# RWKV recurrence: the last join of the triangular inverse gives way to two solves by 64-token halves

## What was changed

The join to 128 (X2, T2, their copies, and `TF`) is left out. The right side is solved in two halves of 64 tokens: F, the half that comes first in the direction of the scan, by its 64x64 inverse (step first); its solution, through the block of A between the halves, is added onto the second half S of the right side, still in PSUM (step cross); then S is solved by its own inverse (step second). TT is kept for each direction, and T is not updated at level 1. The order of a round is rewritten: turn1 now stands ahead of right. Semaphore names and a memset are cut from the diff.

```diff
--- before.py
+++ after.py
@@ -2853,9 +2853,10 @@
     END, K8, K9 = UNITS - 1, NTA - 2, NTA - 1
     BY_TILE = [(h + 4 * (g ^ turn), g) for turn in range(2) for h in range(HN // 2) for g in range(2)]
 
-    PERIOD = (("inv_in", 0), ("keep", -1), ("right", -1), ("X2", -1), ("right_out", -1), ("X2_out", -1), ("tri_in", 1), ("turn1", 2), ("solve0", 1), ("solve1", 1), ("y_var", 1),
-              ("T2", -1), ("turn1_out", 2), ("T2_out", -1), ("y_silu", 1), ("y_root", 1), ("turn0", 2), ("X0", 0), ("X0_out", 0), ("u", -1), ("turn0_out", 2),
-              ("pairs0", 2), ("T0", 0), ("solve2", 1), ("pairs1", 2), ("u_out", -1), ("pairs0_out", 2), ("load_in", 3), ("y_load", 0), ("pairs2", 2),
+
+    PERIOD = (("inv_in", 0), ("turn1", 2), ("right", -1), ("turn1_out", 2), ("turn0", 2), ("first_in", -1), ("tri_in", 1), ("solve0", 1), ("solve1", 1), ("y_var", 1),
+              ("first", -1), ("X0", 0), ("first_out", -1), ("X0_out", 0), ("cross", -1), ("turn0_out", 2), ("cross_out", -1), ("T0", 0), ("y_silu", 1), ("y_root", 1),
+              ("pairs0", 2), ("second", -1), ("solve2", 1), ("pairs1", 2), ("second_out", -1), ("pairs0_out", 2), ("load_in", 3), ("y_load", 0), ("pairs2", 2),
               ("T0_out", 0), ("out", -1), ("pairs1_out", 2), ("solve3", 1), ("pairs3", 2), ("pairs2_out", 2), ("y_scale", 1), ("X1", 0),
               ("m", -1), ("sums", 3), ("flip", 1), ("inv_out", 1), ("pairs3_out", 2), ("X1_out", 0), ("before", 3), ("load_v", 2), ("scale", 0), ("out_out", -1), ("sums_out", 3),
               ("m_out", -1), ("y_end", 1), ("y_load_z", 0), ("y_center", 0), ("y_square", 0), ("y_bonus", 0), ("T1", 0), ("late", 3), ("late_out", 3), ("gain", 3), ("T1_out", 0),
@@ -2866,8 +2867,8 @@
     ENDING = tuple(p for p in PERIOD[:sums_at] if p[0] not in LATER) + PERIOD[sums_at:sums_at + 1]
     ENDING += tuple(p for p in PERIOD if p[0] in LATER) + PERIOD[sums_at + 1:]
     FINAL = (("y_load", K8), ("y_load_z", K8), ("y_load_z", K9), ("y_var", K8 - 1), ("y_center", K8), ("y_bonus", K8), ("y_bonus", K9),
-             ("keep", END), ("right", END), ("X2", END), ("right_out", END), ("X2_out", END), ("T2", END), ("T2_out", END),
-             ("y_silu", K8 - 1), ("y_root", K8 - 1), ("y_scale", K8 - 1), ("y_end", K8 - 1), ("u", END), ("u_out", END),
+             ("right", END), ("first_in", END), ("first", END), ("first_out", END), ("cross", END), ("cross_out", END),
+             ("y_silu", K8 - 1), ("y_root", K8 - 1), ("second", END), ("second_out", END), ("y_scale", K8 - 1), ("y_end", K8 - 1),
              ("y_square", K8), ("y_silu", K8), ("y_silu", K9), ("y_var", K8), ("out", END), ("out_out", END), ("y_root", K8), ("y_scale", K8), ("y_load", K9), ("y_end", K8),
              ("y_center", K9), ("y_square", K9), ("y_var", K9), ("y_root", K9), ("y_scale", K9), ("y_end", K9))
 
...
@@ -2930,8 +2931,7 @@
         T0 = sb("T0", [P, 2, HN, HD])
         TT0 = sb("TT0", [P, 2, HN, HD])
         T = sb("T", [P, HN, HD])
-        TT = sb("TT", [P, HN, HD])
-        TF = sb("TF", [P, 2, HN, P])
+        TT = sb("TT", [P, 2, HN, HD])
         X = sb("X", [P, HN, HD])
         M = sb("M", [P, 2, 4, P])
         Mc = sb("Mc", [P, 2, 4, P])
@@ -3129,7 +3129,7 @@
                     lv = int(what[1])
                     if lv == 0:
                         pe.wait_ge((s.t_in_f, s.t_in_b)[d], (i + 1) * (4 * DMA))
-                        wait(pe, s.tf_last, n)
+                        wait(pe, s.tt_out, n * (NL - 1))
                     else:
                         pe.wait_ge(s.tt_out, n * (NL - 1) + lv)
                     for h, g in BY_TILE:
@@ -3141,22 +3141,12 @@
                     if lv:
                         pe.wait_ge(s.tt_out, n * (NL - 1) + lv)
                     pe.wait_ge(s.x_out, n * (NL - 1) + lv + 1)
+                    turned = lambda h, g: TT[halves[g], d, h, :] if lv else TT0[halves[g], d, h, :]
+                    if lv == 0:
+                        for h, g in BY_TILE:
+                            pe.matmul(C(T_ps[halves[g]], h), turned(h, g), X[halves[g], h, :], start=True, stop=True)
                     for h, g in BY_TILE:
-                        turned = TT[halves[g], h, :] if lv else TT0[halves[g], d, h, :]
-                        pe.matmul(C(T_ps[halves[g]], h), turned, X[halves[g], h, :], start=True, stop=True)
-                    for h, g in BY_TILE:
-                        turned = TT[halves[g], h, :] if lv else TT0[halves[g], d, h, :]
-                        op = pe.matmul(C(TT_ps[halves[g]], h), X[halves[g], h, :], turned, start=True, stop=True)
-                    op.then_inc(s.t_mm, 1)
-                if what == "X2":
-                    pe.wait_ge(s.tt_out, n * (NL - 1) + NL - 1)
-                    for h in range(HN):
-                        op = pe.matmul(C(X_ps[halves[1 - d]], h), A[halves[d], a, h, 0, halves[1 - d]], T[halves[d], h, :], start=True, stop=True)
-                    op.then_inc(s.x_mm, 1)
-                if what == "T2":
-                    pe.wait_ge(s.x_last, n + 1)
-                    for h in range(HN):
-                        op = pe.matmul(C(TT_ps[halves[d]], h), X[halves[1 - d], h, :], TT[halves[1 - d], h, :], start=True, stop=True)
+                        op = pe.matmul(C(TT_ps[halves[g]], h), X[halves[g], h, :], turned(h, g), start=True, stop=True)
                     op.then_inc(s.t_mm, 1)
                 if what == "right":
 
@@ -3166,18 +3156,28 @@
                     wait(pe, s.o_out, n)
                     for b in range(4):
                         for to in halves:
-                            pe.matmul(ru[to, b * P:(b + 1) * P], arT[:, a, b, 0, to], Mc[:, d, b, :], start=True, stop=False)
+                            pe.matmul(ru[to, b * P:(b + 1) * P], arT[:, a, b, 0, to], Mc[:, d, b, :], start=b == 0 or to == halves[d], stop=False)
                         for h in (2 * b, 2 * b + 1):
                             for to in halves:
-                                op = pe.matmul(ru[to, h * HD:(h + 1) * HD], A[:, a, h, 2, to], v[:, a, h * HD:(h + 1) * HD], start=False, stop=h % 2 == 1)
+                                op = pe.matmul(ru[to, h * HD:(h + 1) * HD], A[:, a, h, 2, to], v[:, a, h * HD:(h + 1) * HD], start=False, stop=h % 2 == 1 and to == halves[d])
                     op.then_inc(s.r_mm, 1)
-                if what == "u":
-                    pe.wait_ge(s.tf_out, n + 1)
-                    pe.wait_ge(s.tf_last, n + 1)
-                    pe.wait_ge(s.r_out, n + 1)
-                    for h in range(HN):
-                        for to in halves:
-                            op = pe.matmul(ru[to, h * HD:(h + 1) * HD], TF[:, d, h, to], R[:, h * HD:(h + 1) * HD], start=True, stop=True)
+                F, S = halves[d], halves[1 - d]
+                heads = [(h, slice(h * HD, (h + 1) * HD)) for h in range(HN)]
+                if what == "first":
+                    pe.wait_ge(s.tt_out, (n + 1) * (NL - 1))
+                    pe.wait_ge(s.first_in, n + 1)
+                    for h, hs in heads:
+                        op = pe.matmul(ru[F, hs], TT[F, d, h, :], R[F, hs], start=True, stop=True)
+                    op.then_inc(s.first_mm, 1)
+                if what == "cross":
+                    pe.wait_ge(s.first_out, n + 1)
+                    for h, hs in heads:
+                        op = pe.matmul(ru[S, hs], A[F, a, h, 0, S], U[F, hs], start=False, stop=h == HN - 1)
+                    op.then_inc(s.cross_mm, 1)
+                if what == "second":
+                    pe.wait_ge(s.cross_out, n + 1)
+                    for h, hs in heads:
+                        op = pe.matmul(ru[S, hs], TT[S, d, h, :], R[S, hs], start=True, stop=True)
                     op.then_inc(s.u_mm, 1)
                 if what == "m" and n < END - 1:
                     pe.wait_ge(s.u_out, n + 1)
@@ -3247,28 +3247,19 @@
                             act.activation(Mc[:, d, b, :], M[:, d, b, :], ACT.Copy, scale=gain[:, n % 4, b:b + 1])
                         act.drain()
                     act.sem_inc(s.mc, 1)
-                if what == "keep":
-
-                    act.wait_ge(s.tt_out, n * (NL - 1) + NL - 1)
-                    wait(act, s.u_mm, n - 1)
-                    for rs in halves:
-                        act.activation(TF[rs, d, :, rs], TT[rs], ACT.Copy)
-                    act.drain()
-                    act.sem_inc(s.tf_out, 1)
-                if what == "X2_out":
-
-                    act.wait_ge(s.x_mm, n * NL + NL)
-                    act.activation(pairwise(X)[halves[1 - d]], X_ps[halves[1 - d]], ACT.Copy).then_inc(s.x_last, 1)
-                if what == "T2_out":
-
-                    act.wait_ge(s.t_mm, n * NL + NL)
-                    act.activation(TF[halves[d], d, :, halves[1 - d]].rearrange("p (q h) t -> p q h t", q=2), TT_ps[halves[d]].rearrange("p q (h t) -> p q h t", t=HD), ACT.Copy).then_inc(s.tf_last, 1)
-                if what == "right_out":
+                F, S = halves[d], halves[1 - d]
```

(27 more changed lines are left out.)

## The computation

```python
def rwkv7_scan(r, w, k, v, kk, a, s0):
    def step(s, inp):
        r_t, w_t, k_t, v_t, kk_t, a_t = inp
        sa = jnp.einsum('bhvk,bhk->bhv', s, -kk_t)
        s = s * w_t[:, :, None, :] + sa[..., None] * (kk_t * a_t)[:, :, None, :] + v_t[..., None] * k_t[:, :, None, :]
        return s, jnp.einsum('bhvk,bhk->bhv', s, r_t)
    ...
    s_fin, ys = lax.scan(step, s0, xs)
    return jnp.swapaxes(ys, 0, 1), s_fin
```

## Where the time went without the edit

| What | Kernel before |
|---|---|
| Profiled execution, time / span | 4469.06 us / 4467.3 us |
| TensorE matmul / VectorE / ScalarE busy, whole span | 89% / 58% / 33% |
| Stretch 2850 to 3330 us (inside the scan): TensorE matmul busy | 434.32 of 480.00 us |
| The same stretch: VectorE / ScalarE busy | 358.62 / 195.55 us |
| Granted TensorE clock: 2850 to 3330 / 3330 to 3360 | 0.91 / 0.61 |
| One add of VectorE into T (L3374), one into TT (L3375), median | 692 / 681 ns |
| One copy of a 128x512 bank by ScalarE (L3268, L3271) / of 64x512 (L3261, L3265) | 597 / 592 ns |
| First X0 matmul to last X1 matmul (L3137, first and last start) | 2801.0 to 3324.6 us |

### Profiler output for the unedited kernel

How to read it: one execution, slowest core, us unless ns; L and a number is a source line. 1 busy time by engine, 2 the same in 40 slices (tenths; PEclk the granted TensorE clock), 3 DMA queues, 4 the chain that set the end, 5 groups by cost and what they waited for, 6 DMA issues and landing times. The chain is left out here.

```text
span 4467.3 us, 70677 instructions
## 1 busy us (share of the span) xinstructions
PE 3997.3 (89%) x27006; PEld 3101.6 (69%) x27006; DVE 2594.6 (58%) x4931; ACT 1464.9 (33%) x3063; POOL 622.6 (14%) x803
## 2 busy tenths in 40 slices
PE   7999999768999989799997597899977999989978
PEld 5877776557888878578776533788766778755647
DVE  5567776657443347734666633777765425556746
ACT  4223232744222235412443301334443311143433
POOL 1111101000000000022111301000010023423320
PEclk9999999879999999899998778999878999989999
DMA  6544432543111134535764113444434335464434
GB/s 210 187 152 139 163 128 91 194 149 100 50 54 47 38 116 163 171 132 191 264 252 164 54 52 120 123 114 128 120 98 149 139 120 186 170 178 115 123 117 148
DMA packets 431466, 604.12 MB, mean 135 GB/s; under 512 B 172086, under 2 KB 289803, under 8 KB 428525
## 3 DMA queue, kind: packets, MB, share of 16 engines
q1 hardware_dynamic: 379156, 424.69, 31.1%
q0 software_dynamic: 51200, 175.06, 10.5%
q10 hardware_dynamic: 792, 0.13, 0.0%
HBM read 435.03 MB, written 164.71 MB: 134 GB/s over the span
## 5 line engine op out<-in xcount | busy, mean ns | idle before, releaser
L154 PE MATMUL g_in_g_acc<-g_in_g_whi,g_in_hi 128*128 128x512 f32 (+1 forms) x832 | 328.6, 395 | 0.4 <-DVE g_in_lo L1432 0.4
L155 PE MATMUL g_in_g_acc<-g_in_g_wlo,g_in_hi 128*128 128x512 f32 (+1 forms) x832 | 319.0, 383 | 0.0
L156 PE MATMUL g_in_g_acc<-g_in_g_whi,g_in_lo 128*128 128x512 f32 (+1 forms) x832 | 318.6, 383 | 0.0
L154 PE MATMUL g_even_g_acc<-g_even_g_whi,h_hi 128*128 128x512 f32 (+1 forms) x720 | 278.0, 386 | 26.6 <-DVE g_even_g_wlo L138 14.8
L155 PE MATMUL g_even_g_acc<-g_even_g_wlo,h_hi 128*128 128x512 f32 (+1 forms) x720 | 274.1, 381 | 0.0
L156 PE MATMUL g_even_g_acc<-g_even_g_whi,h_lo 128*128 128x512 f32 (+1 forms) x720 | 274.0, 381 | 0.0
L1677 DVE SCALAR_TENSOR_TENSOR rows<-up_acc,up_taps,rows 128x1023 f32<-128x1023 f32 x88 | 112.9, 1282 | 272.3 <-ACT rows L1652 265.0
L154 PE MATMUL g_odd_g_acc<-g_odd_g_whi,h_hi 128*128 128x512 f32 x544 | 216.0, 397 | 22.2 <-DVE g_odd_g_wlo L138 15.0
L1601 PE MATMUL up_acc<-h_hi,up_w_hi 128*128 128x512 f32 x704 | 221.1, 391 | 13.1 <-DVE up_w_lo L1691 11.1
L1601 PE MATMUL up_acc<-h_hi,up_w_lo 128*128 128x512 f32 x704 | 220.4, 391 | 0.0
L1601 PE MATMUL up_acc<-h_lo,up_w_hi 128*128 128x512 f32 x704 | 220.3, 391 | 0.0
(11 more groups left out here) (654 smaller groups left out, 9382.8 us busy)
## 6 DMA issues: line engine op xcount, KB each, us to landing
rest<-in_w_down SPq DMA_DIRECT2D x66, 512.0 KB, 3.5
g_in_g_raw<-in_w_in SPq DMA_DIRECT2D x96, 256.0 KB, 3.8
P<-g_in_g_o POOLq DMA_DIRECT2D x96, 256.0 KB, 2.8
g_in_m_w<-in_ada_w SPq DMA_DIRECT2D x24, 1024.0 KB, 5.6
up_w_buf<-in_w_up SPq DMA_DIRECT2D x42, 512.0 KB
U<-g_even_g_o POOLq DMA_DIRECT2D x80, 256.0 KB, 3.1
g_odd_x<-U3p SPq DMA_DIRECT2D x24, 768.0 KB, 7.4
g_in_m_w<-in_w_ada SPq DMA_DIRECT2D x16, 1024.0 KB, 6.3
```

The costliest lines, as they stand in the source:

```text
L154: pe.matmul(bank[:, :wd], hi[:, k, tt], w_h, start=k == 0, stop=False)
L155: pe.matmul(bank[:, :wd], hi[:, k, tt], w_l, start=False, stop=False)
L156: op = pe.matmul(bank[:, :wd], lo[:, k, tt], w_h, start=False, stop=k == KC - 1)
```

## Forecast, written ahead of the run

TensorE was taken to bound the scan; saved work against new waiting made a round 0.6 to 1.1 us slower, the low clock perhaps 0.5 to 1 more. Taken as 1.4 us over 20 rounds, 28 us: 4486 us, range 4440 to 4520.

## On the chip

Slower: a run takes 0.98% more time than it did.

The changed kernel takes 4505.05 us (median of four runs, 4500.18 to 4508.31) against 4459.55 us for the kernel before: a ratio of 1.0098, with a 95% interval of 1.0086 to 1.0111. It is slower by some 45 us.

What follows compares the result with a forecast made beforehand.

Steps and rivals of the forecast that it cites:

- TensorE's work saved: Per unit, X2, T2, u and T1's level-1 product go, first, cross and second come: some 1.3 us saved at full clock.
- the prediction's way to the other side: VectorE reaches weigh early in rounds without y_ steps, the saved 1.3 us come through: about 4435 us; faster by over 0.2%, 0.26.
- old waits for the copies around T2: TensorE's waits in a round, of which about 0.5 us was to go, set against the added idle time.
- The wait: At turn1, now heading the round without right and X2 before it: some 2.4 us more TensorE idle time a round.
- the 0.69 us: One add that VectorE loses, by which weigh was to end earlier, taken off the 3.1 us of new waiting.
- The clock: Behind the longer wait before turn1, low TensorE clock in rounds that now escape it: perhaps another 0.5 to 1 us on average.
- T0 now follows X0 with only cross between: In TensorE's order of the round; noted in the prediction without a size.

## Afterwards

### Why the prediction was right in its direction and short in its size

The change replaces the last join of the inverse by two solves of 64 tokens each, and rewrites the order of the steps of a round. It made the kernel 45 us slower where the prediction said 28 us. In a round the prediction had 1.4 us more; measured are 2.2 us over the whole scan (42.2 us in 19 rounds) and 2.86 us in the rounds without normalisation steps.

**Main cause, shown.** The new order puts the transposes turn1, which wait for VectorE's step weigh, ahead of the step right, which doesn't; and X2, which stood there too, is gone. TensorE takes its steps in order, so it stands idle: in a round without normalisation steps 3.10 us where it was 0.20, over the scan's middle 74.3 us where it was 17.0. With right alone put back ahead of turn1, the kernel took 4474 us, a ratio of 1.0049 to the kernel before where the changed kernel has 1.0098; with pairs0 (the first pair products, which VectorE copies into A) put back ahead of T0 as well, 4464 us, level with the kernel before (ratio 1.001, 0.9991 to 1.0029). And the old arithmetic with nothing but turn1 moved to the head took 4555 us (ratio 1.0226). So the order is what costs; for the arithmetic of the half solves the interval leaves 0.29% at most, some 13 us, and the trace with both steps put back leaves nothing (scan 610.9 us, 612.6 before).

**TensorE's work saved: right in size, and the step that failed most.** The prediction took 1.3 us a unit off TensorE for X2, T2, u and half of T1, against first, cross and second. At full clock the same four rounds hold 95.14 us of TensorE before and 88.93 with right put back, 1.55 us less a round. (The prediction's own terms were a little off: it took u at 1.48 us, a row with the clock partly low; at full clock u takes 1.15 us, which makes the sum 1.1.) But with both steps back in place a round takes 23.77 us against 24.23 before: of 1.55 us only 0.46 arrive, where the prediction let the whole 1.3 us count. The rest is idle time of TensorE (95.09 - 88.23 = 6.86 us in four rounds, 1.7 us a round, where it was 0.44): it waits 1.15 us for weigh, before the change 0.20, and some 0.6 us for the copy ahead of first. X2 and T1's product for T, some 2 us of what was saved, had stood just where TensorE waits for VectorE's weigh, and VectorE has only one add of 0.69 us less to do. So the prediction's way to the other side, 4435 us with the whole saving coming through, was not reached in either of the better orders. The prediction also let about 0.5 us a round of old waits for the copies around T2 fall away; in the rounds without normalisation steps there was nothing of that size to lose, as all of TensorE's idle time was 0.44 us a round.

**The wait: right in kind, a little small.** Predicted were 2.4 us more a round: right and X2 (3.1 us) no longer fill the time, less the 0.69 us by which weigh would end earlier for the add it no longer has ahead of it. It grew by 2.90 us. The step that failed is the 0.69 us: from the start of T1's last product to turn1 it was 2944.48 - 2939.18 = 5.30 us before, and 2952.45 - 2947.22 = 5.23 us after. T1 has become shorter by its first product, so it ends (2948.37 us) while VectorE is still at the state update ahead of T1_out (until 2948.78 us), and the saved add is lost there:

```profile
2947.94 0.84 DVE L3338 TENSOR_TENSOR rwkv_M<-rwkv_Mc,rwkv_om 64x256 f32<-64x256 f32 x2
2948.90 0.69 DVE L3366 TENSOR_TENSOR rwkv_TT<-rwkv_wx,rwkv_TT 128x512 f32<-128x512 f32 x1
```

**The clock: right in kind, a little small.** Predicted were 0.5 to 1 us a round. It was 1.75 us in rounds without normalisation steps, measured by filling the wait with 12 useless matmuls: the clock stayed at 1.00 where the changed kernel had 0.91, and the round fell from 27.09 to 25.34 us. The prediction was an average over all rounds, and by that measure it is nearly met: the 12 matmuls took 22.9 us off the whole scan, 1.1 us a round. The rounds without normalisation steps had no low clock before (clock 1.00 from 2850 to 3050 us; after, 0.93 in the first half of that stretch and 0.90 in the second). TensorE runs at one of two levels here, 1.2 or 2.4 GHz: behind the wait the groups of right start 0.43 us apart, at full clock 0.23. On this the Trainium skill, "TensorE: Matmul & The Clock Gate", Part 1, says that "the default state is throttled, and activity releases the throttle"; the runs with the filled wait agree, as useless activity was enough to hold the clock at 1.00.

**What was seen and not priced.** The prediction noted that T0 now follows X0 with only cross between, but not what it does to VectorE. pairs0 has slipped behind T0, whose wait for X0_out it now shares, and VectorE waits 1.3 us a round for its matmuls (16.5 us in 13 waits; 0.4 us before). Putting pairs0 back, after right, took the round from 24.85 to 23.77 us, 1.08 us. All these misses point the same way, towards a slower kernel, so the direction was not luck.

The account of a round without normalisation steps, in the order in which the steps were put back: 24.23 us before, less 0.46 for the change in its best order tried, plus 1.08 for pairs0 behind T0, plus 2.24 for turn1 ahead of right (1.75 of it the clock), gives 27.09 us. These are four rounds of one trace each; the mean of all nine such rounds tells the same: 24.50 us before, 27.12 after, 25.12 with right put back, 23.96 with both, 25.34 with the wait filled by 12. The seven rounds with normalisation steps behind them took 209.3 us before and 221.2 us after; with right alone put back they took 208.9 us, so there the place of right and turn1 is the whole loss. It isn't split further into wait and clock there: the wait of turn1 is 5.4 to 9.7 us after, and with both steps back still 3.45 to 7.74, though these rounds then took 208.0 us.

### What to carry to other kernels

On an engine that takes its work in order, a step that waits for nobody is worth its length as filler at the place where the engine would wait: when a rewrite removes such steps, look first at which wait they were covering. Work saved on the busiest engine pays nothing where it stood in the time of a wait for another engine, so price the round for both. And on TensorE a wait can cost twice, once by its own length and once by the work behind it at half the clock: 3.10 us in a round did so here, where 1.15 us left the clock at 1.00.

### What the runs showed of the hardware

- Useless work made the kernel faster. 12 matmuls of the identity a unit, put into a wait of 3.10 us that they don't outlast, took 22.9 us off the scan and the ratio to the kernel before from 1.0098 to 1.0059; turn1 began no earlier, and the clock of the rounds without normalisation steps was 1.00 in place of 0.91. 20 of them, which outlast the wait, took 12.4 us off the scan (ratio 1.0066).
- A 128x128 f32 matmul with 128 columns costs more than its shape beside the others led me to expect: 40 instructions took 4.71 us, 0.12 us each, with weight loads of 192 ns, where the 128x64 ones of right, also with 128 columns, load in 138 ns and follow one another within 0.06 us. The filler had been sized by the latter, which is why 20 overran the wait. The transposes of turn1, 128x128 too, could have told: 8 of them take about 1 us, with loads of 141 ns.
- 16 instructions on one 64x64 quarter of the array take as long as 32 that alternate between the two quarters on the diagonal: X2 1.14 us for 16, X0 1.15 us for 32 in the kernel before. So first, cross and second, one quarter each, run at half the rate of X0 (second 1.14 us for 16). On this the Trainium skill, "TensorEngine Tiling (Array Packing)", section Overview, says that the array can be reconfigured into four independent 64x64 tiles; the rows agree for two of them, which give a factor of two; no step of this kernel was seen to use all four.
